# Norm weights moved beside the projection, first products split into high and low parts, root read from PSUM, last squares joined on VectorE

## What was changed

It does five things.

- In the post-norm of the second layer's mixer and of both MLPs, the gate-and-norm weight is multiplied in before the root is known: ScalarE scales the prompt columns of each output tile right after squaring it, VectorE the sample columns (`sample_gain`). `post_norm` is left with two operations per pair. The first layer's mixer keeps the old form.
- The first two tiles of `lora`, `out` and `up0` run, for each pair, the two products with the activation's high part as soon as ScalarE has made it, and the product with the low part when VectorE has.
- In the second layer the pre-norm's spread root goes to banks 4 and 5 and is read from PSUM by the multiplications; the copy to SBUF is kept in the first layer alone.
- VectorE adds the squares of tiles 6 and 7 (`last_squares`), and TensorE sums seven tiles of squares instead of eight.
- `sq` signals come after the scaling, except for the last tile.

```diff
@@ -805,16 +805,35 @@
                                       start=(k == 0 and n_ == 0), stop=(k == kt - 1 and n_ == 2))
                     return last
 
+                def high_step(s, k):
+                    for w in (WH, WL):
+                        for hf in range(2):
+                            mm(ps[:, 2 * s + hf, 0:HALF], w[:, s, k], operand(k, 0)[:, HALF * hf:HALF * hf + HALF], k == 0 and w is WH, False)
+
+                def low_step(s, k):
+                    for hf in range(2):
+                        last = mm(ps[:, 2 * s + hf, 0:HALF], WH[:, s, k], operand(k, 1)[:, HALF * hf:HALF * hf + HALF], False, k == kt - 1)
+                    return last
+
                 if parts:
                     pe.wait_ge(lo_done, g0 + 2)
                     for j, part in enumerate(parts):
                         if name[:2] == "bb":
                             wait_stage(pe, "ve_rt", *part)
-                        else:
-                            wait_mark(pe, "ve", *part)
+                            for t in range(2):
+                                for k in (2 * j, 2 * j + 1):
+                                    last = step((g0 + t) % 2, k)
+                                if j == len(parts) - 1:
+                                    last.then_inc(mm_done, 1)
+                            continue
+                        wait_mark(pe, "ac", part[0], part[1].replace("ms", "mh").replace("h0.", "hi0.").replace("h1.", "hi1."))
                         for t in range(2):
                             for k in (2 * j, 2 * j + 1):
-                                last = step((g0 + t) % 2, k)
+                                high_step((g0 + t) % 2, k)
+                        wait_mark(pe, "ve", *part)
+                        for t in range(2):
+                            for k in (2 * j, 2 * j + 1):
+                                last = low_step((g0 + t) % 2, k)
                             if j == len(parts) - 1:
                                 last.then_inc(mm_done, 1)
 
@@ -1273,12 +1292,15 @@
                     for b in range(NBLK):
                         last = mm(token_sums(3)[:, b], S1[:, 0, block_of(b)], ones[:, 0:2])
                 for j in range(4 if name == "n1" or l else 0):
-                    wait_mark(pe, "ac", l, f"sq{tag}.{j}")
-                    for i in (2 * j, 2 * j + 1):
+                    if j < 3:
+                        wait_mark(pe, "ac", l, f"sq{tag}.{j}")
+                    else:
+                        wait_mark(pe, "ve", l, "q" + tag)
+                    for i in (2 * j, 2 * j + 1) if j < 3 else (2 * j,):
                         for b in range(NBLK):
-                            last = mm(token_sums(3)[:, b], S1[:, i, block_of(b)], ones[:, 0:2], i == 0 and b == 0, i == KD - 1)
+                            last = mm(token_sums(3)[:, b], S1[:, i, block_of(b)], ones[:, 0:2], i == 0 and b == 0, j == 3)
                 mark(last, l, name)
-                spread_root(l, name, tag, 2)
+                spread_root(l, name, tag, 4 if l else 2)
 
             def parameters(l, name):
 
@@ -1475,7 +1497,12 @@
 
                 ac.wait_ge(psum_read_v, freed(START[l, name] + i + 1, "v"))
                 do(ACC[:, i], S1[:, i], ACT.Square)
-                mark(l, f"sq{tag}.{i}")
+                if i == KD - 1:
+                    mark(l, f"sq{tag}.{i}")
+                if l or tag == "f":
+                    do(S1[:, i, 0:SEQ], S1[:, i, 0:SEQ], ACT.Copy, scale=MUL[:, 1 if tag == "m" else 3, i, 0:1])
+                if i < KD - 1:
+                    mark(l, f"sq{tag}.{i}")
 
             def root(l, tag):
 
@@ -1997,7 +2024,16 @@
             def add_square(l, tag, i):
 
                 wait_mark(ve, "ac", l, f"sq{tag}.{i}")
+                if i == 1 and (l or tag == "f"):
+                    sample_gain(tag, 0)
                 tt(ACC[:, 0], ACC[:, 0], ACC[:, i], ADD)
+                if i < KD - 1 and (l or tag == "f"):
+                    sample_gain(tag, i)
+
+            def sample_gain(tag, i):
+
+                view = S1[:, i, SEQ:TOK].rearrange("p (b t) -> p b t", t=DEC_T)
+                tt(view, view, MUL[:, 1 if tag == "m" else 3, i, 1:NSTREAM, None].to_broadcast([128, DEC_B, DEC_T]), MUL_)
 
             def by_stream(a):
 
@@ -2027,11 +2063,13 @@
                 if before:
                     before()
                 wait_mark(ve, "pe", l, pe_name + "b")
-                after(ve.tensor_copy(RS, five_blocks(2)))
+                root_ = five_blocks(4) if l else RS
+                if l == 0:
+                    after(ve.tensor_copy(RS, five_blocks(2)))
                 for j in range(5):
                     if j < 4:
                         two = slice(2 * j, 2 * j + 2)
-                        tt(S1[:, two], X[:, two], RS[:, None, :].to_broadcast([128, 2, TOK]), MUL_)
+                        tt(S1[:, two], X[:, two], root_[:, None, :].to_broadcast([128, 2, TOK]), MUL_)
                         tt(by_stream(S1[:, two]), by_stream(S1[:, two]), of_stream(MUL[:, 2 * w, two]), MUL_)
                         tt(by_stream(S1[:, two]), by_stream(S1[:, two]), of_stream(MOD[:, 24 * w + 2 * j:24 * w + 2 * j + 2]), ADD)
                         mark(l, f"hx{tag}.{j}")
@@ -2041,12 +2079,25 @@
                         tt(H[1][:, two], S1[:, two], H[0][:, two].bitcast(F32), SUB)
                         mark(l, f"h{tag}.{j - 1}")
 
+            def last_squares(l, tag):
+
+                wait_mark(ve, "ac", l, f"sq{tag}.3")
+                tt(S1[:, KD - 2], S1[:, KD - 2], S1[:, KD - 1], ADD)
+                mark(l, "q" + tag)
+
             def post_norm(l, tag, w, pe_name, done):
                 inverse_root(l, tag, pe_name, 1)
+                folded = l or tag == "f"
+                if folded:
+                    sample_gain(tag, KD - 1)
                 wait_mark(ve, "pe", l, pe_name + "b")
                 for j in range(4):
                     two = slice(2 * j, 2 * j + 2)
                     tt(S1[:, two], S1[:, two], five_blocks(0)[:, None, :].to_broadcast([128, 2, TOK]), MUL_)
+                    if folded:
+                        tt(X[:, two], X[:, two], S1[:, two], ADD)
+                        mark(l, f"x{tag}.{j}")
+                        continue
                     for t in (2 * j, 2 * j + 1):
                         stt(X[:, t, 0:SEQ], S1[:, t, 0:SEQ], MUL[:, 2 * w + 1, t, 0:1], X[:, t, 0:SEQ], MUL_, ADD)
                     tt(by_stream(S1[:, two]), by_stream(S1[:, two]), of_stream(MUL[:, 2 * w + 1, two]), MUL_)
@@ -2454,6 +2505,7 @@
                     split(1, 1, 8)
                     modulated(l, "mod", (0, 16), ALL_SCALES[0:1])
                 if l:
+                    last_squares(l, "0")
                     modulated(l - 1, "modn", (0, 48), ALL_SCALES)
                 if l == 0:
                     for j in range(4):
@@ -2518,6 +2570,7 @@
                     modulated(l, "mod1", (16, 40), ALL_SCALES[1:3])
                 ve.wait_ge(x_back, 16 * (l + 1))
                 post_norm(l, "m", 0, "mix", "x1")
+                last_squares(l, "1")
                 pre_norm(l, "1", 1, "n1")
                 for f in range(8):
                     gemm(l, f"up{f}")
```

More of the change, by code:

```diff
@@ L240, in marks_ve @@
 def marks_ve():
-    return count_marks(lambda l: ["q0"] * (l == 0) + ["var0", "rs0"] + pre_marks("0") + ["lora"],
-                       lambda l: ["mg0", "mg1", "ms0", "mg2", "ms1", "mg3", "ms2", "ms3", "qm", "varm", "rsm"] + four("xm") + ["x1", "var1", "rs1"] + pre_marks("1") + ["mod2"] * (l == 0) + ["qf", "varf", "rsf"] + four("xf") + ["x2"])
+    return count_marks(lambda l: ["q0", "var0", "rs0"] + pre_marks("0") + ["lora"],
+                       lambda l: ["mg0", "mg1", "ms0", "mg2", "ms1", "mg3", "ms2", "ms3", "qm", "varm", "rsm"] + four("xm") + ["x1", "q1", "var1", "rs1"] + pre_marks("1") + ["mod2"] * (l == 0) + ["qf", "varf", "rsf"] + four("xf") + ["x2"])
 def marks_ac():
```

## The computation

```python
def _rms_norm(x, g):
    y = x * rsqrt(mean(x * x, axis=-1) + NORM_EPS)
    return y * g

def _layer(x, c, ...):
    mod = silu(c) @ ada_w + ada_b
    sh1, sc1, gt1, sh2, sc2, gt2 = split(mod, 6)
    h = _rms_norm(x, norm_pre[0]) * (1 + sc1) + sh1
    mix = _token_mixer(h, ...)            # ends in: merged @ w_out
    x = x + gt1 * _rms_norm(mix, norm_post[0])
    h = _rms_norm(x, norm_pre[1]) * (1 + sc2) + sh2
    f = square(relu(h @ w_ffn_up)) @ w_ffn_down
    x = x + gt2 * _rms_norm(f, norm_post[1])
```

## The kernel as it stood

| what | value |
|---|---|
| time before, median of 3 | 4370.78 us (4370.35 to 4376.68) |
| profiled execution, its own time | 4371.16 us |
| its span | 4369.4 us |
| TensorE matmul busy | 4103.3 us (94%) |
| VectorE / ScalarE busy | 2001.2 us (46%) / 1382.2 us (32%) |
| chain that ended last: TensorE / VectorE / ScalarE / DMA | 85% / 7% / 3% / 2% |
| mean granted TensorE clock | 0.968 |

### Its profile

How to read it: one execution, slowest core, us unless ns; L and a number is a source line. 1 busy time by engine, 2 the same in 40 slices (tenths; PEclk the granted TensorE clock), 3 DMA queues, 4 the chain that set the end, 5 groups by cost and what they waited for, 6 DMA issues and landing times.

```text
span 4369.4 us, 84061 instructions
## 1 busy us (share of the span) xinstructions
PE 4103.3 (94%) x36066; PEld 3659.4 (84%) x36066; DVE 2001.2 (46%) x3164; ACT 1382.2 (32%) x2163; POOL 289.7 (7%) x463
## 2 busy tenths in 40 slices
PE   6999999999999988999989999999999899889997
PEld 5888898988876677999978888988888666779997
DVE  3545544444255544333354454444442555554444
ACT  4333333333322322222233333343332223232222
POOL 1000000000101111000100000000000111000000
PEclk8999999999999997999979999999999999989998
DMA  6122212222345564434421222122223465412222
GB/s 193 55 60 67 69 60 63 66 61 69 131 161 199 193 197 144 125 117 123 123 73 57 64 70 66 60 60 68 60 70 112 162 219 184 152 39 74 75 75 68
DMA packets 476461, 446.07 MB, mean 102 GB/s; under 512 B 18766, under 2 KB 408968, under 8 KB 475216
## 3 DMA queue, kind: packets, MB, share of 16 engines
q1 hardware_dynamic: 417136, 251.74, 19.0%
q0 software_dynamic: 41568, 155.70, 10.9%
q10 hardware_dynamic: 17408, 33.56, 2.1%
HBM read 344.48 MB, written 96.45 MB: 101 GB/s over the span
## 4 chain that ended last, share of the span: by engine, by line
PE 85%; DVE 7%; ACT 3%; DMA 2%; issue 2%; POOL 0%; DVEq 0%; ACTq 0%; SPq 0%; POOLq 0%
PE ps L740 82%; DVE scr L1922 3%; PE ps L744 2%; ACT scr L1380 2%; DVE acc L1922 1%; DMA scr<-in_ada_w_dram 1%; DVE h_lo L1922 1%; DVE w_lo L1935 1%; DVE lw L1922 0%; DVE scr L1924 0%; DMA scr<-in_state_ret_dram 0%; ACT scr L1530 0%; ACT w_hi L1393 0%; DMA out_dram<-scr 0%; DMA w_raw<-in_w_out_dram 0%
## 5 line engine op out<-in xcount | busy, mean ns | idle before, releaser
L740 PE MATMUL ps<-h_hi,w_hi 128*128 128x320 f32 x4544 | 1104.6, 325 | 108.1 <-DVEq L1930 54.5
L740 PE MATMUL ps<-h_lo,w_hi 128*128 128x320 f32 x4544 | 1043.4, 311 | 0.0
L740 PE MATMUL ps<-h_hi,w_lo 128*128 128x320 f32 x4544 | 1042.4, 311 | 0.0
L740 PEld LDWEIGHTS ps<-h_hi,w_hi 128*128 128x128 f32 x4544 | 748.9, 190 | 198.3 <-issue 174.1
L740 PE MATMUL ps<-scr 64*64 64x64 f32 (+10 forms) x13248 | 807.5, 249 | 4.7 <-DVEq L2072 4.7
L740 PEld LDWEIGHTS ps<-h_lo,w_hi 128*128 128x128 f32 x4544 | 768.0, 190 | 0.0
L740 PEld LDWEIGHTS ps<-h_hi,w_lo 128*128 128x128 f32 x4544 | 767.0, 190 | 0.0
L740 PEld LDWEIGHTS ps<-scr 64*64 64x64 f32 (+4 forms) x13248 | 590.2, 141 | 201.0 <-issue 177.1
L1393 ACT ACTIVATE w_hi<-w_raw 128x1024 fp32r<-128x1024 f32 (+1 forms) x468 | 410.7, 878 | 706.6 <-PE ps L740 664.3
L1935 DVE TENSOR_TENSOR w_lo<-w_raw,w_hi 128x1024 fp32r<-128x1024 f32 (+1 forms) x468 | 469.3, 1003 | 311.0 <-ACT w_hi L1393 289.8
L1380 ACT ACTIVATE scr<-ps 128x512 f32<-128x512 f32 (+9 forms) x723 | 343.7, 475 | 751.3 <-PE ps L740 531.4
(11 more groups left out here) (152 smaller groups left out, 3000.4 us busy)
## 6 DMA issues: line engine op xcount, KB each, us to landing
w_raw<-in_w_in_dram SPq DMA_DIRECT2D x180, 512.0 KB, 3.7
scr<-in_ada_w_dram POOLq DMA_DIRECT2D x40, 1024.0 KB, 6.4
scratch_z<-scr SPq DMA_DIRECT2D x124, 320.0 KB, 2.2
scr<-in_state_ret_dram POOLq DMA_DIRECT2D x64, 512.0 KB, 4.8
out_dram<-scr ACTq DMA_DIRECT2D x64, 512.0 KB, 3.0
w_raw<-in_w_ffn_up_dram SPq DMA_DIRECT2D x64, 512.0 KB, 4.0
w_raw<-in_w_ffn_down_dram SPq DMA_DIRECT2D x128, 256.0 KB, 2.6
scr<-scratch_z POOLq DMA_DIRECT2D x24, 1280.0 KB, 8.5
```

What stands on the lines that cost most here:

```text
L740: return pe.matmul(out, lhsT, rhs, start=start, stop=stop, skip_group_check=True)
```

## A guess before measuring

TensorE was taken to set the time nearly everywhere, the change acting only in norm gaps. Terms of 3.5 + 6.4 + 1.7 + 1.5 + 2.8 give about 16 us of gain: 4355 us, between 4347 and 4363.

## Timing with the edit

Change in run time: -0.27%.

| | before | after |
|---|---|---|
| time, median of 20 executions each on one chip | 4371.81 us (4365.73 to 4378.67) | 4360.8 us (4351.74 to 4372.47) |
| profiled execution: own time, span | 4371.16, 4369.4 us | 4360.62, 4358.8 us |
| mean granted TensorE clock | 0.968 | 0.969 |

After to before is 0.9973, with a 95% interval of 0.9965 to 0.9981: 11.8 us less, between 8.3 and 15.3. The changed kernel measured a second time, on another chip, gave 0.9978 (0.9969 to 0.9988).

The account below looks back on a forecast made before the run.

Parts of the forecast that it names:

- the change acts in the norm gaps alone: Whole kernel: TensorE sets the time nearly everywhere; the change acts only in the few norm gaps.
- Folded post-norm: Post-norm pairs: 4.13 us falls to about 3.08; 3.5 us at the program's end, at most 1.05 in two other norms.
- Root read from PSUM: Second layer's pre-norms: the copy of the root, 0.82 us, goes twice, 1.7 us in all.
- Early starts and the later signal: `lora`, `up0`: start 1.5 us earlier, wait 1.2 longer, net 0.4 each, 1.5 in all; `out` 1.4 net, twice.
- a longer wait was priced as idle time alone: Third weight tile wait, 1.33 us: grows 1.2 us, as the signal comes four matmuls before the end instead of twelve.
- the shorter sums: Three norms: ten of 80 sum matmuls go in each, about 2.1 us each, 6.2 together.
- The rival named in the forecast: Later signal, longer queues and squeezed output transfers cost more than the starts give: near 4376 us; chance of slower 0.03.
- The longer queues: Rival's second part: longer ScalarE and VectorE queues beside the projections add cost; no separate size or chance given.
- squeezed output transfers: Rival's third part, program's end: closing transfers closer together; 3.5 us counted there instead of some 4.2; no separate chance.

## Review

### Why the prediction came out right, and where it was too high

The forecast was 4355 us, some 16 us faster, in a range of 4347 to 4363. The time came out at 4360.8 us against 4371.8, inside the range, with 12 us gained (8 to 15 by the interval) and 10 us in a second measurement (5 to 14). The direction held, and the stretches in which the change acts got shorter by what was forecast for them; the forecast gain lies just outside both intervals. That the total lies inside the range owes something to luck, as two shifts elsewhere, which the forecast has not, nearly cancel (below).

**The cause of the gain.** The kernel got faster mainly because the seven stretches in which TensorE waits around the norms and projection starts got shorter: in one trace of each kernel together 277.2 us instead of 293.8, that is 16.6 us, against 15.9 forecast for them. Two parts were undone by themselves and their totals moved as forecast: the early start on the high parts (undone, the kernel took 4366.2 us, about 5 us more) and the folded norm weight (undone, 4361.6 us, a ratio 0.0007 higher, about 3 us; its end of the program 3.8 us longer in the trace). Their intervals overlap with the changed kernel's, the second widely, so that these two shares of the total are likely and not shown.

**What the forecast left out.** It says that the change acts in the norm gaps alone. Outside the seven stretches two things differ between the five traces of kernels with early starts and the five of kernels without. The first layer's mixer, from the third weight tile of the first projection on, took 1488.0 to 1490.0 us with them and 1496.4 to 1498.1 without, some 8 us less, by shorter stretches at the lower clock. The four parts behind the starts of `out` and `up0` took 1048.5 to 1052.8 us with them and 1043.4 to 1047.3 without, some 6 us more. No run isolates either, and the second layer's mixer shows no such difference (1490.0 to 1494.5 and 1489.7 to 1495.1 us). So part of what undoing the early starts cost may have come by the first mixer and not by the stretches.

**Folded post-norm.** Forecast: a pair falls from 4.13 to 3.08 us, and at the program's end that is worth 3.5 us. Measured: 3.16 us a pair, and an end of 26.8 us instead of 30.6, 3.8 us. Right.

**Root read from PSUM.** Forecast: 0.82 us, twice. The 0.82 us copy is gone; in the second layer's first norm the first projection stands 2.44 us nearer to the root's spread, 9.52 us before and 7.08 after, and 1.58 us of that belong to the start on the high part, so 0.86 us to the copy. Right in place; no run put the copy back alone, so its share of the total is not shown.

**Early starts and the later signal.** Forecast: starts 1.5 us earlier each, but a wait for the third weight tile 1.2 us longer, because the second tile's eight high products now stand ahead of the first tile's signal, which lets its weight buffer be overwritten. Measured at the second `lora`: 1.58 us earlier. The wait grew from 1.33 us to 2.50 at `lora` and from 0.80 to 1.97 at `out`, 1.17 us each; at the second `up0` it was 3.24 us, and 2.07 with the signal put back. That is the mechanism, and the wait has its size. The net gains by place differ from the forecast: the second `lora` lost 1.2 us net when its early start was undone, not 0.4, and `out`, for which 1.4 was put in without a row to read it from, gained 1.2 each time. All waits for low parts of weights together went from 16.2 to 22.7 us.

**The step that failed: a longer wait was priced as idle time alone.** When the wait for the third tile of `up0` ends, the matmul pairs behind it can start 0.53 us apart instead of 0.29, because the granted clock is then at its lower level, 1.2 GHz, and not at the higher, 2.4 GHz. Two executions of the changed kernel show both, behind waits of 3.24 and 3.23 us at the same place (window in us and its length, then busy time and number of TensorE's matmuls, of its weight loads, of VectorE, ScalarE and GpSimd, granted clock, DMA share, GB/s):

```profile
3885.12:3890.60 5.48, 5.48 (x20) 5.48 (x21) 2.64 (x3) 0.99 (x2) 0.00 (x0) 0.50 0.34 99
```

```profile
3878.11:3883.60 5.49, 5.49 (x37) 5.49 (x38) 2.65 (x3) 1.00 (x2) 0.00 (x0) 1.00 0.33 99
```

The Trainium skill (TensorE: Matmul & The Clock Gate, section Back-to-back issue gap) gives a gap of N/1.2 ns for a matmul of N columns at the lower level; an estimate from it for two of 320 columns is 0.53 us, and the trace agrees with its 0.53 us. The same page of the Trainium skill, section HAM oscillation — how this bites in real kernels, describes a kernel whose TensorE waits for its next slice of operand, there on a transfer, and then starts every tile at the lower level; here the wait is for VectorE's low part, and the trace agrees in some executions and not in others.

Counted over the traces: with the later signal the lower clock followed in 6 of 8 waits at `up0` (3.2 to 3.5 us long) and in 4 of 8 at `out` (1.9 to 2.0 us), in 0 of 8 at `lora` (2.50 us). With the signal where it was before it followed in 4 of 12 at `up0` (2.07 to 2.36 us) and in none of 24 at `out` and `lora` (0.7 to 1.3 us). Each slow pair costs 0.24 us; 68 slow pairs in four traces are 4.1 us an execution, 20 in six are 0.8 us. So by this count the later signal costs some 3.3 us by the clock, beside 7 us of waiting; the forecast has only the waiting. With the first tile's low products alone moved ahead of the second tile's high ones, the kernel took 4352.8 us, about 8 us less than the changed kernel, with intervals that just touch; 7 us were expected from the waits. The 3.3 us were not isolated: that total does not need them, and over all time outside the stretches the kernels with the later signal are not longer (4031.4 us against 4033.6). That a fall reaches the work behind it is seen in the second layer's MLP: from the third weight tile of its `up0` to the last spread it took 442.8 to 443.8 us in the five of ten traces in which the clock did not fall there, and 444.2 to 446.9 us in the five in which it did.

The same MLP in one trace of each kernel, from about the end of that wait on (columns as above). Before, with no fall:

```profile
3896.00:4336.00 440.00, 437.78 (x2976) 436.41 (x2976) 182.35 (x226) 117.08 (x161) 0.00 (x0) 1.00 0.25 72
```

After, with a fall:

```profile
3885.00:4328.00 443.00, 440.65 (x2976) 439.29 (x2976) 184.38 (x234) 122.75 (x170) 0.00 (x0) 0.99 0.25 72
```

The same 2976 matmuls took 3 us longer behind the longer wait, at a mean granted clock of 0.99 instead of 1.00.

**The term that did not show: the shorter sums.** Forecast: ten of 80 sum matmuls less in each of three norms, 6.2 us, and 6.4 us for the norms with what the fold adds and costs there. In place it holds: 80 matmuls in 17.23 us became 70 in 15.09, and the sample multiplication that was put between the last two additions of squares costs 0.33 us (idle before the sums 4.10 us, 3.77 before), as forecast. But the total does not follow. With this addition alone in the kernel before, the touched stretches were 5.8 us shorter and the time unchanged (4370.4 against 4370.7 us, ratio 0.999 to 1.0008); with it taken out of the changed kernel, 4356.4 us, not slower, though its stretches were 4.2 us longer. With ten more sum matmuls in each norm the kernel was 7 to 8 us slower, where 6.5 were put in. The three results do not fit one price. Time in these sums is not free, by the last; at least part of what the forecast counted for them is missing, by the first two. Intervals are 4 us to either side, and two executions differed by 4.3 us at the start of the program alone, where their work is the same; whether the missing microseconds are lost to the clock later on or are scatter stays open.

**The rival named in the forecast**, that the later signal and the longer queues cost more than the starts give, fell as a whole: it named 4376 us and the kernel took 4360.8, and with the early starts undone it was slower and not faster. Its first part was the right place to look: the later signal takes back about 8 us of what the change could gain, twice what the total fell short by. The longer queues were not tested by themselves; of squeezed output transfers the end of the program shows nothing, as it is 3.8 us shorter.

### What to carry to other kernels

When products are reordered so that work can begin sooner, look at which product of the first tile now closes it: a buffer's release moves with it, and putting the closing product of one tile ahead of the next tile's other work kept the start and won about 8 us here. When a wait of TensorE gets longer, look at the pace of the matmuls behind it too, over several traces, as the lower clock follows it in some executions. Look also at parts that the change does not touch: here a mixer 8 us shorter and other parts 6 us longer hid behind a sum that hardly moved. A term of a few microseconds in a kernel of 4.4 ms is judged by medians over many executions, and best from both sides (taken out, and doubled), since a stretch that is shorter in the trace may not shorten the whole.

### What was not expected of the hardware

Waits of nearly the same length in the same kernel were followed by the lower clock or not: at `lora` 2.50 us never, in eight cases, at `out` 1.9 to 2.0 us in four of eight. A slow stretch was four to ten pairs long, 1.0 to 2.4 us lost.

The time lost to the lower clock outside any edit is large beside the change: the mean granted clock of the changed kernel's executions ran from 0.965 to 0.971, and one thousandth of 4360 us is about 4 us. The fastest execution of the kernel before took 4365.5 us and of the changed kernel 4349.8 us, 15.7 us apart; the medians are 11 us apart.
